# The last four down matrices of each layer by halves of their columns, and the late keys and values one turn earlier

## Chip, cores and metric

One core of a Trainium2 chip. The metric is the device time of one launch in microseconds (us), the median of three runs. Engines: PE is TensorE, DVE is VectorE, ACT is ScalarE, POOL is GpSimd, SP is SyncE, whose queue issues nearly all loads.

## What is computed

A trunk of two layers on 256 tokens of width 1024, all in float32. Layer 0 mixes tokens by a convolution module, layer 1 by multi-head latent attention (MLA). Each layer then attends to 256 memory tokens with 4 heads, and ends with a mixture of 32 experts in 4 groups of 8. A final RMSNorm follows. The parts that the change touches:

```python
def hierarchical_moe(h, ...):                     # weights: gate, up (32, 1024, 256), down (32, 256, 1024)
    ...                                           # top 1 group, top 2 of its 8 experts: combine[token, expert]
    y = jnp.zeros_like(xt)
    for e in range(N_EXPERTS):
        he = jax.nn.silu(xt @ w_gate[e]) * (xt @ w_up[e])
        y = y + combine[:, e:e + 1] * (he @ w_down[e])

def mem_cross_attention(h, mem_n, wq, wkv, wo):   # keys and values depend on the memory alone
    k, v = jnp.split(mem_n @ wkv, 2, axis=-1)
    ...

h = h + hierarchical_moe(rms_norm(h, norm_ffn[i]), ...)
...
return rms_norm(h, final_norm)
```

## The kernel before

Every engine runs a program written out by hand, and they meet at semaphores. All large weights pass through one **ring** of 12 units of 1 MB in SBUF (`ring`, a unit is 2048 floats on each of 128 partitions). SP loads unit after unit in a fixed order; before unit i it waits until the last use of unit i - 12 (`last_tile`, `slot_free`, `unit_used`). PE waits for a unit at `landed` or `wait_unit`. All results of PE go through 8 PSUM banks, each a named tile: `filled` counts those that PE has filled, and the owner (`dve` or `act`) counts those that it has copied away.

**A sweep** over the experts of a layer has four turns, one for each group of 8 experts, worked as two quads of 4 experts side by side in 32 columns each. The code overlaps turns: a `prologue`, three `turn` parts, and an `epilogue`. On PE a part runs: transposes of the scatter matrices (`puts`), gate and up of quad 1, transposes of its hidden values (`mid(0)`), the downs of quad 0 (`downs(0)`), their scatter to the tokens (`scatter(0)`), then `mid(1)`, `downs(1)` and `scatter(1)`, with the gather and the gate and up of the next turn in between. `downs(q)` makes two tiles, `yd{q}_0` and `yd{q}_1`, for the halves of 512 of the output columns; DVE copies the first to `yslot`, ACT the second. `scatter(q)` multiplies each half by the scatter matrices into four tiles `sc{q}_{half}_{token tile}`, and DVE adds each to the residual `h` (L1491). A float32 matmul shows as two records in the trace.

In the epilogue each `down` unit of quad 1 is one DMA of 1 MB, 8 KB in a row on each partition. SP may issue these four when the gate matmuls of the last turn's quad 1 are done (`half_used`).

**Late keys and values.** Some memory keys and values of layer 1 are made in layer 0's sweep, ahead of the halves of `scatter(1)`: `LATE` says which in which turn. A key unit takes one unit of the ring (L1893), the value pair two (L1882). ACT keeps the results at the end of its part (`late_kept`), and PE waits for this at the end of the turn.

**The end.** In ACT's program a layer's sweep is followed by a load of the table for Sqrt (`load_table(ACT.Sqrt)`, L900). After layer 1 ACT makes, for each of the two token tiles, the square sum of the residual (L892) and Sqrt (L894), DVE the reciprocal and the scaling by the final gain (L1644, L1645), and SP stores the tile (L810). In layer 0 the MLA's transposes and loads come after the sweep (L1677, L622).

## Time and profile before

| | |
|---|---|
| three runs, us | 947.24, 942.84, 944.94 (median 944.94) |
| the profiled execution, us | 945.67, span 943.8 |
| busy, share of the span | PE 88%, weight loads 55%, DVE 35%, ACT 19%, POOL 4% |
| mean granted TensorE clock | 0.958 |
| read from HBM | 262.53 MB, 279 GB/s over the span |
| chain that ended last | PE 52%, DMA 27%, DVE 15%, ACT 2% |

A timeline row gives the start, the busy time, engine, line, operation, tiles, shapes and the number of merged instructions, and in brackets the idle time before it and who ended that. The chain of waits follows the last instruction back to what released it, step by step. A landing is the moment at which a DMA's semaphore is raised. PEclk is the granted TensorE clock as a share of 2.4 GHz; 1.2 GHz is 0.50.

### The profile page before, as it was taken

What the parts mean: (1) busy time and instruction counts of PE and PEld (TensorE: products, weight loads), DVE (VectorE), ACT (ScalarE), POOL (GpSimd) and SP (SyncE); (2) the same over time, 40 slices, a digit from 0 to 9 for tenths busy, and PEclk for the clock granted to TensorE, in tenths of its full rate; (3) what the DMA queues carried; (4) which work ended last, traced back from release to release, by engine and by line L of the source; (5) the groups of instructions that cost most, each with busy time, mean ns of one, the idle gap of its engine ahead of it and who ended that gap; (6) DMA issues with size and microseconds to landing.
All of it is one profiled execution on the core that took longest, in us unless ns stands there. A gap on an engine that the chain in (4) does not pass through costs nothing.

```text
span 943.8 us, 12652 instructions
## 1 busy us (share of the span) xinstructions
PE 835.1 (88%) x5194; PEld 517.5 (55%) x5194; DVE 325.9 (35%) x802; ACT 183.9 (19%) x445; POOL 36.9 (4%) x69
## 2 busy tenths in 40 slices
PE   8999999999998788876989999999998986787777
PEld 7888545685475454533544456558746553443332
DVE  3999983112242012121122346210315211222024
ACT  5201023111211011000013436420312110100112
POOL 3200000000000000000000006400000000000000
PEclk9999999999999899888999999999999998988999
DMA  9897433644559999999999460354434799999994
GB/s 311 222 365 237 128 119 133 215 142 164 192 182 376 412 420 421 411 421 413 421 400 387 159 210 1 136 225 151 148 120 139 302 422 421 420 422 422 422 421 175
DMA packets 75418, 264.45 MB, mean 280 GB/s; under 512 B 9134, under 2 KB 34736, under 8 KB 50780
## 3 DMA queue, kind: packets, MB, share of 16 engines
q1 hardware_dynamic: 75134, 262.91, 72.1%
q8 instruction: 43, 0.70, 0.3%
q10 hardware_dynamic: 222, 0.68, 0.2%
q14 instruction: 19, 0.16, 0.0%
HBM read 262.53 MB, written 1.05 MB: 279 GB/s over the span
## 4 chain that ended last, share of the span: by engine, by line
PE 52%; DMA 27%; DVE 15%; ACT 2%; issue 1%; POOL 1%; SPq 1%; POOLq 0%; DVEq 0%; ACTq 0%
DMA ring<-in_moe_w_up_dram 14%; DMA ring<-in_moe_w_down_dram 12%; PE bank L1705 12%; DVE scratch L1264 10%; PE bank L1693 7%; PE bank L1925 7%; PE bank L1960 4%; PE bank L1905 3%; PE bank L1975 2%; PE bank L2084 2%; PE bank L1805 2%; PE bank L2059 2%; PE bank L1893 1%; PE bank L1784 1%; PE bank L1882 1%; PE bank L2106 1%
## 5 line engine op out<-in xcount | busy, mean ns | idle before, releaser
L1925 PE MATMUL bank<-ring,scratch 128*32 128x256 f32 x1840 | 134.0, 417 | 41.2 <-DMA ring<-in_moe_w_up_dram 35.9
L1925 PEld LDWEIGHTS bank<-ring,scratch 128*32 128x32 f32 x1840 | 66.8, 120 | 105.2 <-DMA ring<-in_moe_w_up_dram 48.3
L1705 PE MATMUL bank<-ring,hT 128*128 128x512 f32 x256 | 110.6, 593 | 0.0
L1960 PE MATMUL bank<-ring,scratch 128*32 128x512 f32 x512 | 70.1, 696 | 36.8 <-DMA ring<-in_moe_w_down_dram 27.4
L1264 DVE SCALAR_TENSOR_TENSOR scratch<-scratch,prmT 128x256 f32<-128x256 f32 x232 | 97.2, 488 | 0.0
L878 ACT ACTIVATE scratch<-bank 128x512 f32<-128x512 f32 (+3 forms) x82 | 42.8, 524 | 201.5 <-PE bank L1960 96.3
L1705 PEld LDWEIGHTS bank<-ring,hT 128*128 128x128 f32 x256 | 48.6, 190 | 59.6 <-issue 58.8
L1476 DVE TENSOR_TENSOR scratch<-scratch,bank 128x256 f32<-128x256 f32 x16 | 6.7, 421 | 189.5 <-ACT scratch L1030 154.2
L1905 PEld LDWEIGHTS bank<-scratch,xhat 128*128 128x128 f32 x512 | 60.5, 196 | 8.0 <-issue 6.2
L1491 DVE TENSOR_TENSOR h<-h,bank 128x512 f32<-128x512 f32 x64 | 44.0, 688 | 60.0 <-PE bank L1975 59.6
L1905 PE MATMUL bank<-scratch,xhat 128*128 128x128 f32 x512 | 62.4, 281 | 1.7 <-DVE rt L1422 1.7
L1960 PEld LDWEIGHTS bank<-ring,scratch 128*32 128x32 f32 x512 | 20.1, 125 | 75.2 <-issue 71.5
L1975 PE MATMUL bank<-scratch 128*128 128x512 f32 x128 | 58.8, 600 | 0.0
L1693 PE MATMUL bank<-hT,ring 128*128 128x256 f32 x256 | 55.7, 380 | 0.8 <-DVE hT L1217 0.8
L1742 PE MATMUL bank<-hT,ring 128*128 128x256 f32 x256 | 55.7, 379 | 0.6 <-DVE hT L1217 0.6
L1693 PEld LDWEIGHTS bank<-hT,ring 128*128 128x128 f32 x256 | 48.5, 190 | 7.6 <-DVE hT L1217 1.1
L1742 PEld LDWEIGHTS bank<-hT,ring 128*128 128x128 f32 x256 | 48.5, 190 | 7.3 <-issue 0.8
L1225 DVE TENSOR_TENSOR h<-h,bank 128x512 f32<-128x512 f32 x16 | 11.0, 688 | 102.3 <-PE bank L1705 102.3
L1975 PEld LDWEIGHTS bank<-scratch 128*128 128x128 f32 x128 | 23.3, 190 | 32.0 <-issue 27.7
L1030 ACT ACTIVATE scratch<-bank 128x256 f32<-128x256 f32 x16 | 6.1, 383 | 170.6 <-PE bank L1925 170.6
L1480 DVE COPY scratch<-bank 128x512 f32<-128x512 f32 x16 | 11.1, 691 | 77.9 <-PE bank L1960 77.9
L1023 ACT ACTIVATE scratch<-bank,prmT 128x128 f32<-128x128 f32 x64 | 18.2, 368 | 78.4 <-PE bank L1905 78.4
(223 smaller groups left out, 887.0 us busy)
## 6 DMA issues: line engine op xcount, KB each, us to landing
ring<-in_moe_w_down_dram SPq DMA_DIRECT2D x64, 1024.0 KB, 16.4
ring<-in_moe_w_gate_dram SPq DMA_DIRECT2D x59, 1024.0 KB, 15.3
ring<-in_moe_w_up_dram SPq DMA_DIRECT2D x56, 1024.0 KB, 18.7
ring<-in_xa_wkv_dram SPq DMA_DIRECT2D x16, 1024.0 KB, 13.5
ring<-in_conv_w_in_dram SPq DMA_DIRECT2D x8, 1024.0 KB, 10.0
ring<-in_xa_wq_dram SPq DMA_DIRECT2D x8, 1024.0 KB, 7.3
ring<-in_xa_wo_dram SPq DMA_DIRECT2D x8, 1024.0 KB, 5.5
ring<-in_conv_w_out_dram SPq DMA_DIRECT2D x4, 1024.0 KB, 6.3
```

Of the source, the lines that this page charges most:

```text
L878: return nc.scalar.activation(dst, src, ACT.Copy)
L1264: ins = v.scalar_tensor_tensor(out=acc, in0=taps, scalar=w, in1=acc, op0=ALU.mult, op1=ALU.add)
L1491: copied_at(v.tensor_tensor(c, c, b[:, :], ALU.add), pl, name)
L1693: ins = mm(b[:, q * T:(q + 1) * T], lhsT=w[:, k, q * P:(q + 1) * P], rhs=src[:, k, :], start=(k == 0), stop=(k == KD - 1))
L1705: ins = mm(b[:, :], lhsT=src[:, k, t * P:(t + 1) * P], rhs=unit(u0 + k // 4, 4, HALF)[:, k % 4, :], start=(k == 0), stop=(k == KD - 1))
L1742: ins = mm(b[:, part * T:(part + 1) * T], lhsT=w[:, k, c:c + P], rhs=hT[:, k, :], start=(k == 0), stop=(k == KD - 1))
L1805: ins = mm(b[:, c * T:(c + 1) * T], lhsT=xv[l][:, m, hd * XHD + c * P:hd * XHD + (c + 1) * P], rhs=xprobT[:, hd % 2, m * T:(m + 1) * T], s ...
L1905: ins = mm(b[:, k * P:(k + 1) * P], lhsT=xhat[:, t, c:c + P], rhs=pick[:, t, q * P:(q + 1) * P], start=(t == 0), stop=(t == TT - 1))
L1925: ins = mm(b[e * SLOTS:(e + 1) * SLOTS, half * FF:(half + 1) * FF], lhsT=xg[:, k, q * QUAD + e, :], rhs=w[e][:, k, :], start=(half == k == ...
L1960: ins = mm(bs[f][e * SLOTS:(e + 1) * SLOTS, :], lhsT=hmidT[:, c, e * SLOTS:(e + 1) * SLOTS], rhs=w[e][:, c, f * HALF:(f + 1) * HALF], star ...
L1975: filled(mm(b[:, :], lhsT=put[:, q, t, :], rhs=yslot[:, q, f * HALF:(f + 1) * HALF], start=True, stop=True))
L2059: ins = mm(b[:, :], lhsT=hT[:, k, t * P:(t + 1) * P], rhs=unit(i, 4, HALF)[:, k % 4, :], start=(k == 0), stop=(k == KD - 1))
```

## The change

The last four down matrices of each layer (quad 1 of the epilogue, in the first sweep `a` only) are loaded by eight DMAs: the first halves of the columns of all four, then the second halves (`load_last_downs`). The first halves count on a semaphore of their own. In `downs(1)` of the epilogue PE waits for the first halves, makes `yd1_0`, scatters it (`scatter(q, [0])`), and then waits for the second halves and makes `yd1_1`; the order of the tiles in the epilogue follows (`LAST_QUAD`). The final norm of layer 1 squares each half of a token tile by itself: four squares of 512 columns, an Identity that puts the first half's sum over D plus epsilon into a bias, and Sqrt with this bias. Of the late work, keys 0 and 1 are in the first turn, both value tiles in the second, and none in the third.

```diff
--- before.py
+++ after.py
@@ -93,6 +93,9 @@
 NEXT_TURNS = {"ga0_0", "ga0_1", "gu0", "ga1_0", "ga1_1"}
 PARTS = {"prologue": [x for x in TURN_TILES if x[0] in NEXT_TURNS], "turn": TURN_TILES,
          "epilogue": [x for x in TURN_TILES if x[0] not in NEXT_TURNS]}
+
+LAST_QUAD = [("yd1_0", "dve"), ("sc1_0_0", "dve"), ("sc1_0_1", "dve"), ("yd1_1", "act"), ("sc1_1_0", "dve"), ("sc1_1_1", "dve")]
+PARTS["epilogue"] = PARTS["epilogue"][:-len(LAST_QUAD)] + LAST_QUAD
 OWNERS = ("dve", "act", "mid", "ga_dve", "ga_act")
 
 
@@ -226,11 +229,11 @@
     U_MOE0 = U_XK1_3 + 1
     HOMES, UP_HOMES = (5, 8), QUAD
 
-    LATE = ([("key", 0)], [("key", 1)], [("value", 0), ("value", 1)])
-    LATE_UNITS = (1, 1, 2)
+    LATE = ([("key", 0), ("key", 1)], [("value", 0), ("value", 1)], [])
+    LATE_UNITS = (2, 2, 0)
     U_LATE = [U_MOE0 + len(FIRST_UNITS) - HOMES[0] + 3 * EG * (k + 1) + sum(LATE_UNITS[:k]) for k in range(3)]
-    U_XK = [[U_XK0 + j for j in range(4)], [U_LATE[0], U_LATE[1], U_XK1_2, U_XK1_3]]
-    U_XV1.append(U_LATE[2])
+    U_XK = [[U_XK0 + j for j in range(4)], [U_LATE[0], U_LATE[0] + 1, U_XK1_2, U_XK1_3]]
+    U_XV1.append(U_LATE[1])
     U_XV = [[U_XK0 + 4, U_XK0 + 6], U_XV1]
     U_DOWN = U_MOE0 + 3 * E - HOMES[0] + sum(LATE_UNITS)
     U_UQ = U_DOWN + N_MLA_DOWN
@@ -489,6 +492,7 @@
             b.unit0 = U_MOE[l] % RING
             b.first_use = [1 if i < b.unit0 else 0 for i in range(RING)]
             b.shifted = sem(f"slots_shifted{l}")
+            a.first_halves_landed = sem(f"first_halves_landed{l}")
             for s, tag in ((a, ""), (b, "more_")):
                 s.l, s.turns, s.parts_of, s.bank0 = l, TURNS, ALL_TILES, 0
                 s.more = s is b
@@ -707,6 +711,17 @@
                 sp.dma_start(dst, src).then_inc(s.landed[slot % RING], 16)
 
 
+            def load_last_downs(s, slot, free):
+
+                for f in range(NH):
+                    for e in range(QUAD):
+                        if f == 0:
+                            free(e)
+                        src = A["moe_w_down"][s.l, (TURNS - 1) * EG + QUAD + e].rearrange("(p k) n -> p k n", p=P)
+                        dst = unit(slot + e, FF // P, D)
+                        landed = s.first_halves_landed if f == 0 else s.landed[(slot + e) % RING]
+                        sp.dma_start(dst[:, :, f * HALF:(f + 1) * HALF], src[:, :, f * HALF:(f + 1) * HALF]).then_inc(landed, 16)
+
             AT_HEADS = f"mo_{H // 2 - 1}"
             home_free = [{7: [(0, f"xo0_{XH - 1}"), (1, f"xo0_{XH - 1}"), (2, f"cout_{NH - 1}_{TT - 1}"), (3, f"xo0_{XH - 1}")],
                           11: [(4, "lr0")]},
@@ -722,7 +737,7 @@
                     ring_units += [(x, k) for x in TURN_UNITS[len(s.homes) - UP_HOMES if k == 0 else 0:-len(FIRST_UNITS)]]
                     ring_units += [(x, k + 1) for x in FIRST_UNITS]
                     if s.late:
-                        ring_units += [(x, 0) for x in LATE[k][:1]]
+                        ring_units += [(x, 0) for x in LATE[k] if x != ("value", 1)]
                     if k == TURNS - 2:
                         ring_units += [(x, k + 1) for x in EPILOGUE_UNITS]
                     elif k == s.written - 1:
@@ -742,6 +757,9 @@
                         values(1, 1)
                         in_two = 1
                         continue
+                    if what == EPILOGUE_UNITS[-QUAD] and group == TURNS - 1:
+                        load_last_downs(s, s.unit0 + i, lambda e: slot_free(s.unit0 + i + e))
+                        return
                     slot_free(s.unit0 + i)
                     load_expert(s, what, group, s.unit0 + i)
 
@@ -777,9 +795,16 @@
                         sp.wait_ge(used, pl.value(count))
                         load_expert(s, TURN_UNITS[u], turn + 1, first + n1 + u)
                 pl = Place(s, "epilogue", repeat=repeat)
-                for u in range(RING, len(EPILOGUE_UNITS)):
+
+                def before_unit(u):
                     used, count = unit_used(pl, TURN_UNITS[u - RING])
                     sp.wait_ge(used, pl.value(count))
+
+                if repeat is None:
+                    load_last_downs(s, first + n1 + RING, lambda e: before_unit(RING + e))
+                    return
+                for u in range(RING, len(EPILOGUE_UNITS)):
+                    before_unit(u)
                     load_expert(s, TURN_UNITS[u], TURNS - 1, first + n1 + u)
 
             def moe(l):
@@ -1169,9 +1194,21 @@
             cross(1)
             route(1)
             moe(1)
-            for t in range(TT):
-                act.wait_ge(dve_freed, Place(sweeps[1][0], "epilogue").freed(f"sc1_{NH - 1}_{t}")[0])
-                rms(7, h[:, t, :], t, xhat[:, t, :])
+            for f in range(NH):
+                for t in range(TT):
+                    act.wait_ge(dve_freed, Place(sweeps[1][0], "epilogue").freed(f"sc1_{f}_{t}")[0])
+                    c = stat[:, 15 + t:16 + t]
+                    sums = stat[:, 58 + t:59 + t] if f else c
+                    n_steps += 1
+                    nc.scalar.activation(xhat[:, t, f * HALF:(f + 1) * HALF], h[:, t, f * HALF:(f + 1) * HALF], ACT.Square,
+                                         accum_out=sums).then_inc(act_step, 1)
+                    act.wait_ge(act_step, n_steps)
+                    if f:
+                        nc.scalar.activation(c, sums, ACT.Sqrt, bias=c, scale=1.0 / D).then_inc(rms_ready, 1)
+                    else:
+                        n_steps += 1
+                        nc.scalar.activation(c, c, ACT.Identity, bias=stat[:, 63:64], scale=1.0 / D).then_inc(act_step, 1)
+                        act.wait_ge(act_step, n_steps)
 
 
 
@@ -1848,14 +1885,15 @@
                 def filled(ins):
                     ins.then_inc(s.sem["filled"], 1)
 
-                def landed(what):
+                def landed(what, wait=True):
 
                     u = (FIRST_UNITS if pl.part == "prologue" else TURN_UNITS).index(what)
                     i = s.unit0 + at + u
                     slot = i % RING
                     a_turn = 16 * GU // RING if pl.part == "turn" and not written else 0
                     a_repeat = 0 if pl.repeat is None else 16 * 3 * E // RING
-                    pe.wait_ge(s.landed[slot], pl.value((16 * (i // RING + 1 - s.first_use[slot]), a_turn, a_repeat)))
+                    if wait:
+                        pe.wait_ge(s.landed[slot], pl.value((16 * (i // RING + 1 - s.first_use[slot]), a_turn, a_repeat)))
                     return slot
 
                 def gate_up_weights(what, q, e, half):
@@ -1885,7 +1923,10 @@
 
                 def late_key(j):
                     b = banks[LATE_BANK]
-                    ready_at(pe, pl, [], ["yd1_1"])
+                    if ("key", j) == LATE[pl.turn][0]:
+                        ready_at(pe, pl, [], ["yd1_1"])
+                    else:
+                        pe.wait_ge(late_kept, j)
                     wait_unit(pe, U_XK[1][j])
                     w = unit(U_XK[1][j], KD, 256)
                     for q in range(2):
@@ -1953,17 +1994,25 @@
 
                 def downs(q):
                     bs = ready_at(pe, pl, [f"yd{q}_{f}" for f in range(NH)], [f"ht{q}"])
-                    w = [unit(landed(("down", q, e, 0)), FF // P, D) for e in range(QUAD)]
+                    in_halves = q and pl.part == "epilogue" and pl.repeat is None
+                    w = [unit(landed(("down", q, e, 0), wait=not in_halves), FF // P, D) for e in range(QUAD)]
                     for f in range(NH):
+                        if in_halves and f == 0:
+                            pe.wait_ge(s.first_halves_landed, 16 * QUAD)
+                        elif in_halves:
+                            for e in range(QUAD):
+                                landed(("down", q, e, 0))
                         for c in range(FF // P):
                             for e in range(QUAD):
                                 ins = mm(bs[f][e * SLOTS:(e + 1) * SLOTS, :], lhsT=hmidT[:, c, e * SLOTS:(e + 1) * SLOTS],
                                          rhs=w[e][:, c, f * HALF:(f + 1) * HALF],
                                          start=(c == 0), stop=(c == FF // P - 1), skip_group_check=True)
                         filled(ins)
-
-                def scatter(q):
-                    for f in range(NH):
+                        if q and pl.part == "epilogue" and f == 0:
+                            scatter(q, [0])
+
+                def scatter(q, halves=range(NH)):
+                    for f in halves:
                         if q and written and s.late and f < len(LATE[pl.turn]):
                             kind, j = LATE[pl.turn][f]
                             if kind == "key":
@@ -1994,7 +2043,7 @@
                 if pl.part == "turn":
                     gate_up(0)
                     gather(1)
-                scatter(1)
+                scatter(1, [1] if pl.part == "epilogue" else range(NH))
                 if pl.part == "epilogue" and pl.repeat is None:
                     pe.wait_ge(s.sem["dve"], pl.value(pl.freed("sc0_0_1")))
                     keep_warm(banks[pl.bank("sc0_0_1")], 3)
```

## Rows read from the trace of the kernel before

**Rows 1.** The page's part 2: busy tenths and rates in 40 slices of the span.
```profile
PE   8999999999998788876989999999998986787777
...
DMA  9897433644559999999999460354434799999994
GB/s 311 222 365 237 128 119 133 215 142 164 192 182 376 412 420 421 411 421 413 421 400 387 159 210 1 136 225 151 148 120 139 302 422 421 420 422 422 422 421 175
```

**Rows 2.** The chain of waits, layer 0's last turn: start us, us, what.
```profile
456.89 6.87 PE bank L1882 x16
...
478.15 0.33 SPq L707
...
479.47 12.74 DMA ring<-in_moe_w_down_dram
...
492.35 5.33 PE bank L1960 x32
497.68 3.63 PE bank L1975 x8
```

**Rows 3.** The chain of waits at the end of layer 1.
```profile
906.98 21.95 DMA ring<-in_moe_w_down_dram
...
935.52 0.70 DVE h L1491
```

**Rows 4.** Timelines of PE, ACT and DVE, 905 to 944 us.
```profile
919.18 5.34 PE L1960 MATMUL bank<-ring,scratch 128*32 128x512 f32 x32 [4.26 <-DMA ring<-in_moe_w_down_dram]
...
929.07 3.64 PE L1960 MATMUL bank<-ring,scratch 128*32 128x512 f32 x32 [0.69 <-DMA ring<-in_moe_w_down_dram]
932.64 3.70 PE L1975 MATMUL bank<-scratch 128*128 128x512 f32 x8
...
928.41 0.38 ACT L878 ACTIVATE scratch<-bank 128x256 f32<-128x256 f32 x1 [3.24 <-PE bank L1951]
932.76 0.60 ACT L878 ACTIVATE scratch<-bank 128x512 f32<-128x512 f32 x1 [3.97 <-PE bank L1960]
933.81 1.28 ACT L900 ACT_TABLE_LOAD   x1 [0.45 <-issue]
935.11 0.20 ACT L900 ACTIVATE stat<-stat 128x1 f32<-128x1 f32 x1
936.30 1.06 ACT L892 ACTIVATE xhat<-h 128x1024 f32<-128x1024 f32 x1 [1.00 <-DVE h L1491]
937.27 0.19 ACT L892 ACTIVATION_READ_ACCUMULATOR xhat<-h 128x1 f32 x1
937.49 0.29 ACT L894 ACTIVATE stat<-stat 128x1 f32<-128x1 f32 x1
...
931.05 0.69 DVE L1480 COPY scratch<-bank 128x512 f32<-128x512 f32 x1 [2.17 <-PE bank L1960]
933.80 0.69 DVE L1491 TENSOR_TENSOR h<-h,bank 128x512 f32<-128x512 f32 x1 [2.06 <-PE bank L1975]
```

**Rows 5.** Windows: per stretch each engine's busy time, then PEclk, DMA share, GB/s.
```profile
920.00:925.00 5.00, 5.00 (x30) 1.44 (x23) 0.69 (x1) 0.42 (x1) 0.00 (x0) 0.71 1.01 421
495.00:500.00 5.00, 5.00 (x26) 1.86 (x19) 1.75 (x3) 1.90 (x3) 0.00 (x0) 0.87 1.08 378
```

**Rows 6.** Timelines of PE and ACT in layer 0.
```profile
341.07 7.11 PE L1925 MATMUL bank<-ring,scratch 128*32 128x256 f32 x128
...
353.23 5.15 PE L1960 MATMUL bank<-ring,scratch 128*32 128x512 f32 x32 [4.61 <-DMA ring<-in_moe_w_down_dram]
...
506.78 1.63 ACT L913 ACTIVATE hT<-bank,prmT 128x256 f32<-128x256 f32 x4 [6.60 <-PE bank L1677]
```

**Rows 7.** Line L892 over the whole span: duration ns min/median/max.
```profile
L892 ACT ACTIVATE scratch<-scratch x4: 399/462/523, 518.4 to 528.3; 128x384 f32<-128x384 f32 x2, 128x256 f32<-128x256 f32 x2
```

**Rows 8.** The chain of waits, layer 0's first turn.
```profile
337.31 15.79 DMA ring<-in_moe_w_down_dram
```

**Rows 9.** Line L705's loads into hT: us from issue to landing, min/median/max.
```profile
DMA to landing us min/median/max: 4.8/4.8/4.9
```

## The prediction

> **What bounds the kernel now.** I read the page's forty slices first [rows 1]. In the two stretches in which the experts are swept (layer 0 from about 300 to 500 us, layer 1 from about 740 to 930 us) the DMA row stands at 9 and the rate at 400 to 422 GB/s, while PE is at 7 to 9. So a sweep lasts as long as its bytes, and PE adds time only behind the last landing. The chain of waits says what follows that landing. In layer 0 the last down matrix lands at 492.21, then come 5.33 us of down matmuls and 3.63 us of scatters, to 501.31 [rows 2]. In layer 1 it lands at 928.93 [rows 3], and 14.9 us follow to the end of the span at 943.8: downs, scatters, additions, and the final norm on ScalarE and VectorE. The timelines of the engines in that tail [rows 4] give the durations for the rest.
>
> Two things in these rows decide the case. First, at the landing of 928.93 PE has only just become ready: the copy of hidden values that the last downs also need runs from 928.41 to 928.79 [rows 4]. The downs of the first quad could begin only when their own weights landed, at 919.18, and took 5.34 us against 3.64 for the second quad [rows 4]; the granted clock is 0.71 of full in 920 to 925 [rows 5], which is part 1.2 and part 2.4 GHz, after 4.26 us of waiting. Second, ScalarE's load of the Sqrt table, 933.81 to 935.09, now runs beside the scatters, and the small activation behind it ends at 935.31, ahead of the 936.22 at which the first residual tile is ready [rows 3, 4].
>
> **Part 1: first halves land early.** The last four megabytes take 928.93 - 919.18 = 9.75 us. With their first halves in front, these are there at about 924.1. PE can't use them: it waits for the copy that ends at 928.79. With the 0.14 us from a landing to the first matmul (928.93 to 929.07 [rows 3, 4]) taken for every wait of PE, the last downs start at 928.93 instead of 929.07. Gain 0.14 us, not 4.9. The split makes pieces of 2 KB out of pieces of 8 KB. The nearest row with 2 KB pieces is the one in which the MLA weights follow, 378 GB/s against 421 [rows 5]. By it the second halves land 9.75 x (421/378 - 1) = 1.1 us later, at 930.0; at an unchanged rate not later at all. Both are hidden, since PE asks for them at 933.5 (below). Four more DMA issues on SP are free: the last of the four now comes at 906.98 [rows 3], 12 us before the stream reaches these bytes. Behind them in SP's queue stand only the MLA loads (layer 0) and the output (layer 1).
>
> **Part 2: the first half's scatter moves ahead of the second half's matmuls.** PE works in order, so it now waits for VectorE's copy of the first half. For layer 1: 16 of the 32 records, 1.82 us. The copy starts 1.98 us after the downs do (931.05 - 929.07) and takes 0.69 [rows 4], so 930.91 to 931.60, and PE starts the scatter at 931.74. Two additions are 0.86 us apart ((935.52 - 933.80)/2 [rows 3, 4]), so two scatters take PE 1.72: 933.46. Second-half downs, 1.82: 935.28. ScalarE's copy starts 0.05 us later and takes 0.60: 935.93. The scatter of the second half starts at 936.07. An addition starts 1.16 us after its scatter (933.80 - 932.64 [rows 4]): 937.23 and 938.09 for the last two, before 935.52 and 936.38. **Cost 1.7 us**: two copies in a row (0.9 and 0.8 us of idle PE) where each hid behind matmuls. If PE's clock falls over these gaps, it costs up to 1.7 us more (5.34 - 3.64); the gap of 0.69 us ahead of 929.07 brought no slow downs [rows 4], so I count nothing for it.
>
> **Part 3: the final norm by halves.** The table load stands in ScalarE's program behind the copy of the second half. That copy now ends at 935.93 instead of 933.36, so with the same 0.45 us ahead of it [rows 4] the load runs 936.38 to 937.66 and its activation ends at 937.88. All four squares stand behind it, also those of the first halves, whose input is ready 3 us before. A square of 512 columns: the row has 0.52 us for 384 and 0.40 for 256 [rows 7], so 0.63, and the read of the sum starts 0.09 before its end (as 937.27 in a square of 1.06 begun at 936.30). So square 0.54, read 0.19, Identity 0.29 (taken from the Sqrt of the same shape [rows 4]), two waits of 0.03: 1.08 us per token tile, and two tiles run 937.91 to 940.07. Then square and read of a second half, 0.76: the first Sqrt starts at 940.83, before at 937.49 [rows 4]. From there the order of work is the old one, and VectorE's two scalings of 1.28 set the end. **Layer 1 ends 3.3 us later**, 1.7 of it from part 2 and 1.6 from here. Bounds for this part: were the work on the first halves hidden, it would give back 0.4 us; with a low clock on top the tail would be near +5.
>
> The Trainium skill, ScalarE: Activation LUTs, section What ACT_TABLE_LOAD costs, counts about 1.38 us of drain with each load, 2.66 in all. The row has 1.28 with 0.45 ahead of it [rows 4]. By the page the tail would be 0.9 us longer, by the row it is as worked out.
>
> **Part 4: late keys and values.** The bytes of layer 0 stay the same, in another order. Two value tiles of 6.87 us on PE leave the third turn [rows 2], and the pattern of the third turn moves to the second as it stands. PE can't keep what it gains in the third turn: it then waits for the first quad's downs, which land 9.75 us ahead of 492.21, at 482.46. From there layer 0 repeats layer 1: 9.75 us to the last downs (919.18 to 928.93) and 7.14 to the last scatters (928.93 to 936.07), 1.72 for these: 501.07, before 501.31. **Gain 0.2 us**: the slow downs move from the second quad, where they are on the path, to the first, where they lie beside the stream, and that pays for part 2. The table load of this layer stays hidden, as ScalarE's next work starts at 506.78 [rows 6]. The first turn gets both keys. SP then waits for the second key ahead of the first quad's last down, and for the next gates ahead of the second quad's. The first key is done at 337.31 [rows 8]. Scatters, the second key (taken as a value's 6.87 [rows 2]), scatters, transposes (0.5) and gates (half of 7.11 [rows 6]) follow: 337.31 + 1.72 + 6.87 + 1.72 + 0.5 + 3.6 = 351.7. The stream has work until 353.10 + 2.5 = 355.6, since the down that landed at 353.10 [rows 8] has one more megabyte ahead of it. That is 3.9 us of cover; the third turn of before has 482.46 - 478.15 = 4.3 [rows 2], and its DMA share does not fall [rows 1]. Cost nothing; up to 2 us if that cover is gone.
>
> **Sum.** 3.3 - 0.2 = +3.1 us. The profiled execution took 945.67 us (span 943.8 and 1.9 around it): it becomes 948.8. The median of the three runs is 0.7 lower, 944.94, so I forecast 948.0.
>
> **Rivals.** (A) Not slower: the head start is used. If the first quad's downs run at 2.4 GHz, PE is ready 1.7 us earlier, and only halves let it start then. That is worth 1.6 us in each layer: 3.1 - 3.2 = -0.1, 944.8 us. Against it: long waits ahead of downs went with slow ones at 919.18, 353.23 and 492.35 [rows 2, 4, 6]. For it: the slow stretch covers only a part of them (0.71 [rows 5]). It decides if the first quad's downs take under 4 us. (B) Slower: Identity isn't in the table that Sqrt is in. Then one load goes ahead of the first Identity and one ahead of the first Sqrt, 2 x 1.28 and some waiting, all on the path: 950.7. It decides as soon as a load shows up behind the one at the end. For it: no Identity runs in this kernel, so no row excludes it. Against it: Square runs under several tables and no load of a table stands at its own line [rows 7].
>
> The Trainium skill, ScalarE: Activation LUTs, section Table sets: the hidden batching unit, says that cheap functions such as identity are in every set. This speaks against (B); no run here shows it yet.
>
> (C) Slower: the stream breaks. It decides once SP issues a quad's last four downs less than 2.3 us before the queue is empty (4.8 us from issue to landing for a lone megabyte [rows 9], less 2.5 of moving it). The first turn's cover is 3.9 us, and a low clock during the keys takes most of it. Price 2 to 5 us over one or two turns: about 951. (D) The change doesn't do what it says, in that the first halves are there but nobody can take them: for the downs that is part 1 of the forecast.
>
> **How the numbers follow.** Forecast as worked out (+1.5 to +4.7): 0.62. (A): 0.15. (B): 0.08. (C): 0.10. Anything else: 0.05, mostly below. The likeliest gives 948.0. The range leaves out the upper part of (C) and the rest, and takes in (A) with the 0.4 given back: 943.9 to 951.5. Half a per cent, 4.7 us, is about what a measurement here can tell from no change. Faster than 940.2: 0.05, the rest. Slower than 949.7: all of (B), most of (C) and a low clock in the tail, 0.21. Within: 0.74.
>
> **What would show it.** Part 1: the last downs wait for ScalarE's copy and not for a DMA. Part 2: about 0.9 us of idle PE between the two halves, released by VectorE's copy, in both layers. Part 3: ACT_TABLE_LOAD starts near 936.4 with no square ahead of it, four squares follow in a row, and the first Sqrt starts 4.9 us after the end of ScalarE's last copy. Part 4: both keys in the first turn, DMA share 1.0 throughout, and layer 0's scatters over within 1 us of 501. The forecast is wrong if a square runs ahead of the table load, if the last downs start over 1 us earlier, or if the DMA share drops in a sweep.

## The result, and the profile after

The changed kernel takes 949.96 us (median of 9 runs, 947.41 to 953.01), beside 944.37 before; the ratio is 1.0064 with a 95% interval of 1.0045 to 1.0083. That is 6.0 us more by the ratio, 4.3 to 7.8 by its interval. Forecast were 948.0, in a range of 943.9 to 951.5, and +3.1 us. The direction and the range hold; the likeliest case, a move of less than half a per cent, does not. The profiled execution took 947.41 us, the shortest of the nine, with a span of 945.5.

The page's part 2 has the same picture as [rows 1], in the DMA engines and the rates:

```profile
DMA  9797333644459999999999550453434799999993
GB/s 307 218 369 234 132 120 133 210 146 178 183 209 374 401 421 420 412 421 422 421 391 369 168 189 1 163 216 133 176 110 169 314 421 421 420 421 422 422 410 121
```

The windows over most of each sweep, and the one of [rows 5] (busy time by engine, then PEclk, DMA share, GB/s):

```profile
300.00:480.00 180.00, 148.60 (x1276) 84.78 (x1274) 30.36 (x66) 18.32 (x48) 0.00 (x0) 0.93 1.02 417
740.00:920.00 180.00, 139.07 (x1324) 74.54 (x1318) 34.08 (x71) 17.28 (x47) 0.00 (x0) 0.91 0.98 407
920.00:925.00 5.00, 5.00 (x26) 1.77 (x18) 1.83 (x3) 0.60 (x1) 0.00 (x0) 0.85 1.05 387
```

The stream does not break in either sweep. At 920 to 925 it runs at 387 GB/s, not 421. The bytes are the same as before and only the pieces differ, 2 KB and not 8 KB.

PE in layer 1's tail, which answers to [rows 4]:

```profile
917.26 5.34 PE L2007 MATMUL bank<-ring,scratch 128*32 128x512 f32 x32 [4.17 <-DMA ring<-in_moe_w_down_dram]
922.53 3.70 PE L2024 MATMUL bank<-scratch 128*128 128x512 f32 x8
...
926.97 1.92 PE L2007 MATMUL bank<-ring,scratch 128*32 128x512 f32 x16 [0.52 <-DVE h L1528]
929.70 1.98 PE L2024 MATMUL bank<-scratch 128*128 128x512 f32 x4 [0.81 <-DVE scratch L1517]
931.62 1.92 PE L2007 MATMUL bank<-ring,scratch 128*32 128x512 f32 x16
934.26 1.98 PE L2024 MATMUL bank<-scratch 128*128 128x512 f32 x4 [0.72 <-ACT scratch L903]
```

The last quad's downs start 9.71 us behind the first quad's (forecast 9.75), released by an engine and not by a DMA. Between the two halves stand gaps of 0.81 us (VectorE's copy) and 0.72 us (ScalarE's copy). No downs behind 926.97 are slow. VectorE's last addition of the first quad, and ScalarE in the same tail:

```profile
926.26 0.69 DVE L1528 TENSOR_TENSOR h<-h,bank 128x512 f32<-128x512 f32 x1 [0.17 <-PE bank L2024]
...
926.49 0.38 ACT L903 ACTIVATE scratch<-bank 128x256 f32<-128x256 f32 x1 [3.24 <-PE bank L1992]
933.61 0.60 ACT L903 ACTIVATE scratch<-bank 128x512 f32<-128x512 f32 x1 [6.73 <-PE bank L2007]
934.66 1.28 ACT L925 ACT_TABLE_LOAD   x1 [0.45 <-issue]
935.95 0.20 ACT L925 ACTIVATE stat<-stat 128x1 f32<-128x1 f32 x1
936.18 0.63 ACT L1203 ACTIVATE xhat<-h 128x512 f32<-128x512 f32 x1
...
936.94 0.29 ACT L1210 ACTIVATE stat<-stat 128x1 f32<-128x1 f32 x1
...
938.34 0.63 ACT L1203 ACTIVATE xhat<-h 128x512 f32<-128x512 f32 x1
...
939.10 0.29 ACT L1207 ACTIVATE stat<-stat 128x1 f32<-128x1 f32 x1
```

ScalarE's copy of the hidden values ends at 926.87 and VectorE's addition at 926.95, and PE starts at 926.97: the trace names the addition as what released it. The table load follows the late copy, every square follows the table load, and the first Sqrt (939.10) comes 12.13 us behind the start of the last downs; before it was 8.42 (937.49 - 929.07). From the first quad's downs to the end of the span it is 945.5 - 917.26 = 28.2 us, before 943.8 - 919.18 = 24.6. **Layer 1's tail is 3.6 us longer**, forecast 3.3.

The chain of waits in layer 0, which answers to [rows 2]:

```profile
354.91 3.64 PE bank L2007 x32
...
481.04 5.34 PE bank L2007 x32
...
497.38 0.61 ACT scratch L903
...
498.03 1.98 PE bank L2024 x4
500.02 1.94 PE bank L1698 x6
501.95 2.78 issue
504.73 3.42 PE bank L1714 x16
```

With both keys in the first turn PE waits only 0.77 us for the next downs (354.91), before 4.61 ([rows 6], 353.23). In the last turn the downs of the first quad take 5.34 us, as forecast, and the scatters end at 500.02, 18.98 us behind the start of these downs; before it was 501.31 - 482.50 = 18.81. But then comes an "issue" gap of 2.78 us, where before it was 1.85 (503.25 to 505.10), and the MLA's transposes start 504.73 - 481.04 = 23.7 us behind these downs, before 505.10 - 482.50 = 22.6. **Layer 0's tail is 1.1 us longer**, forecast 0.2 shorter. The two tails make 4.7 us.

The same places in the kernel before, with ScalarE's last copy in layer 0's sweep:

```profile
482.50 3.64 PE L1960 MATMUL bank<-ring,scratch 128*32 128x512 f32 x32 [0.52 <-ACT scratch L878]
...
497.74 0.60 ACT L878 ACTIVATE scratch<-bank 128x512 f32<-128x512 f32 x1 [7.32 <-PE bank L1960]
...
505.10 2.44 PE L1677 MATMUL bank<-ident,h 128*128 128x128 f32 x16 [1.85 <-issue]
```

### The profile page after: what moved, and what is told of

It is laid out like the page before. It is cut to its first block, busy times and chain, and to the rows that moved or that the text cites. A ratio compares the mean times of both kernels' runs of the same rounds, so it can differ in the third digit from the quotient of the medians.

```text
span 945.5 us, 12668 instructions
## 1 busy us (share of the span) xinstructions
PE 834.7 (88%) x5194; PEld 517.7 (55%) x5194; DVE 325.9 (34%) x802; ACT 185.3 (20%) x451; POOL 37.0 (4%) x69
## 4 chain that ended last, share of the span: by engine, by line
PE 51%; DMA 27%; DVE 15%; ACT 2%; issue 2%; POOL 1%; SPq 1%; POOLq 0%; ACTq 0%; DVEq 0%
DMA ring<-in_moe_w_up_dram 14%; DMA ring<-in_moe_w_down_dram 12%; PE bank L1742 12%; DVE scratch L1301 10%; PE bank L1730 7%; PE bank L1966 7%; PE bank L2007 5%; PE bank L1946 3%; PE bank L2024 3%; PE bank L2133 2%; PE bank L1842 2%; PE bank L2108 1%; PE bank L1821 1%; PE bank L1934 1%; PE bank L1920 1%
## 5 line engine op out<-in xcount | busy, mean ns | idle before, releaser
L1966 PE MATMUL bank<-ring,scratch 128*32 128x256 f32 x1840 | 140.5, 433 | 44.5 <-DMA ring<-in_moe_w_up_dram 34.6
L2007 PE MATMUL bank<-ring,scratch 128*32 128x512 f32 x512 | 65.0, 650 | 30.4 <-DMA ring<-in_moe_w_down_dram 20.5
L1730 PE MATMUL bank<-hT,ring 128*128 128x256 f32 x256 | 55.7, 380 | 0.8 <-DVE hT L1254 0.8
## 6 DMA issues: line engine op xcount, KB each, us to landing
ring<-in_moe_w_up_dram SPq DMA_DIRECT2D x56, 1024.0 KB, 19.1
ring<-in_moe_w_down_dram SPq DMA_DIRECT2D x16, 512.0 KB, 14.3
```

The costliest lines, as they stand in the source:

```text
L1730: ins = mm(b[:, q * T:(q + 1) * T], lhsT=w[:, k, q * P:(q + 1) * P], rhs=src[:, k, :], start=(k == 0), stop=(k == KD - 1))
L1966: ins = mm(b[e * SLOTS:(e + 1) * SLOTS, half * FF:(half + 1) * FF], lhsT=xg[:, k, q * QUAD + e, :], rhs=w[e][:, k, :], start=(half == k == ...
L2007: ins = mm(bs[f][e * SLOTS:(e + 1) * SLOTS, :], lhsT=hmidT[:, c, e * SLOTS:(e + 1) * SLOTS], rhs=w[e][:, c, f * HALF:(f + 1) * HALF], star ...
```

## The experiments

All times are ratios to the kernel before, run on the same chip. "Way" is the time from the end of ScalarE's last copy in layer 0's sweep to the first transpose of the MLA; "tail 0" runs from the start of the first quad's last-turn downs to that transpose, "to MLA" from the same downs to the MLA's query projection of the second token tile (537.27 before), "tail 1" from the first quad's downs of layer 1 to the end of the span; all four from the one profile of each kernel. "Us" is the ratio on 944.5. In the warmed kernel before, the first quad's downs of layer 0 are themselves put off by the warming matmuls (they start at 486.38), so the two times that start there are left out.

| kernel | ratio (95%) | us | way | tail 0 | to MLA | tail 1 |
|---|---|---|---|---|---|---|
| before | 1 |  | 6.76 | 22.6 | 54.8 | 24.6 |
| changed | 1.0064 (1.0045 to 1.0083) | +6.0 | 6.75 | 23.7 | 55.7 | 28.2 |
| changed, again | 1.0071 (1.0052 to 1.0091) | +6.7 | 6.70 | 24.2 | 56.3 | 28.1 |
| late work only | 0.9980 (0.9966 to 0.9995) | -1.9 | 6.67 | 21.0 | 51.9 | 25.0 |
| without the late work | 1.0045 (1.0029 to 1.0061) | +4.3 | 6.80 | 22.1 | 54.1 | 28.2 |
| table load early | 1.0045 (1.0029 to 1.0061) | +4.3 | 6.76 | 23.7 | 55.9 | 26.8 |
| whole norm | 1.0038 (1.0025 to 1.0051) | +3.6 | 6.72 | 23.7 | 55.7 | 26.3 |
| scatters together | 0.9975 (0.9961 to 0.9989) | -2.4 | 6.74 | 20.8 | 51.7 | 25.3 |
| changed, warmed | 1.0049 (1.0032 to 1.0067) | +4.6 | 6.72 | 22.0 | 58.0 | 26.5 |
| before, warmed | 1.0055 (1.0037 to 1.0073) | +5.2 | 6.70 |  |  | 26.4 |
| no warming behind | 1.0057 (1.0037 to 1.0076) | +5.4 | 6.69 | 23.3 | 55.3 | 28.2 |
| scatters together, quiet queue | 0.9954 (0.9938 to 0.9969) | -4.3 | 5.09 | 19.1 | 50.1 | 25.0 |
| best of layer 1 | 0.9959 (0.9943 to 0.9975) | -3.9 | 6.75 | 21.2 | 52.2 | 23.8 |
| both | 0.9940 (0.9918 to 0.9963) | -5.7 | 5.06 | 19.1 | 50.0 | 23.7 |

**The changed kernel again.**

> The changed kernel once more, unaltered. Its two tails account for 4.7 us of the 5.6 us by which the medians differ: in layer 1 the way from the start of the first quad's last-turn downs to the end of the span went from 24.7 to 28.2 us, in layer 0 the way from the same downs to the MLA's transposes from 22.6 to 23.7 us, most of it a gap of PE ahead of these transposes (1.85 us before, 2.78 after). Theory T (the tails are all): layer 1's tail is 28.2 us again, median ratio to before 1.004 to 1.006. Rival C (the stream breaks, or the low clock comes in the sweeps or the tail): a profile of another execution shows a tail over 29 us, or the DMA share below 0.97 somewhere in a sweep. Rival G (the gap ahead of layer 0's transposes is chance): it comes back near 1.9 us.

Tail 1 and the gap ahead of the transposes (2.73 us) came back, so neither is chance. The stream is whole again, and in the tail only the first quad's downs are slow, as before. The profile of the first comparison was a lucky one elsewhere: its stretch from layer 0's transposes to layer 1's first-quad downs took 412.5 us, against 414.1 before and 414.0 here.

**Late work only.** `LATE` as in the change, the rest as before.

> Before, with only the late keys and values moved (both keys in the first turn, values in the second, none in the third); downs and norm as before. Theory T: layer 1 unchanged (24.7 us tail); in layer 0 the slow downs move to the first quad, the second quad's take 3.64 instead of 5.33 us, so the kernel is 1.7 us faster, 942.7. Rival C (moving the late work costs the sweep): slower than before by 2 us or more, with the first turn's stream broken or more low clock in turns 1 and 2.

```profile
481.07 5.13 PE L1963 MATMUL bank<-ring,scratch 128*32 128x512 f32 x32 [4.56 <-DMA ring<-in_moe_w_down_dram]
...
491.07 3.64 PE L1963 MATMUL bank<-ring,scratch 128*32 128x512 f32 x32 [1.02 <-DMA ring<-in_moe_w_down_dram]
...
502.04 2.00 PE L1677 MATMUL bank<-ident,h 128*128 128x128 f32 x16 [1.76 <-issue]
```

As theory T has it: 5.13 us of downs in the first quad, 3.64 in the second, and a gain of 1.4 us by the medians (943.01 and 944.40) and 1.9 by the ratio. Moving the late work is a gain, small but clear of 1, and rival C falls.

**Without the late work.** The changed kernel with `LATE` as before.

> The changed kernel, with the late keys and values where they were before. Theory T: layer 1's tail 28.2 us as in the changed kernel; in layer 0 PE is ready for the second quad at 490.5, and the first halves are there (487.5), so the head start is used: downs begin 1.7 us earlier than before, scatters end 1.8 us earlier. Sum +3.6 - 1.8 = +1.8 us, 946.2. Rival C: as the moved late work is what costs, this kernel gives back 4 us or more of the 5.6.

```profile
481.65 3.64 PE L2004 MATMUL bank<-ring,scratch 128*32 128x512 f32 x32 [1.02 <-DMA ring<-in_moe_w_down_dram]
...
489.66 1.92 PE L2004 MATMUL bank<-ring,scratch 128*32 128x512 f32 x16 [0.52 <-DVE h L1528]
...
503.70 2.90 PE L1714 MATMUL bank<-ident,h 128*128 128x128 f32 x16 [2.83 <-issue]
```

Here PE reaches the first quad's downs warm, and it uses the head start: the last downs begin 8.01 us behind the first quad's, where the whole matrices took 9.85 (492.35 - 482.50). The forecast for these steps holds, and yet the kernel is 4.3 us slower, not 1.8, and its tail 0 is only 0.5 us shorter than before. The gap ahead of the transposes is 2.83 us. So what was missing in my sum lies in the kernels with interleaved scatters and not in the late work; what the change gains by moving it (1.9 us alone) vanishes with the interleaving.

**Table load early.** In the changed kernel, layer 1 only:

```diff
+                if pl.part == "epilogue" and pl.repeat is None and l == 1:
+                    load_table(ACT.Sqrt)          # behind ScalarE's copy of the first quad
```

> The changed kernel, with layer 1's load of the Sqrt table behind the ScalarE copy of the first quad (some 3 us of idle time there) instead of behind that of the second. Theory T: the squares start 1.5 us earlier (0.45 us behind the last copy instead of 1.28 + 0.2 + 0.45), layer 1's tail 26.7 us, and the kernel is 1.5 us faster than the changed one. Rival (the table load lies beside the scatters also in the changed kernel): no difference.

Tail 1 fell by 1.4 us to 26.8 (expected 26.7). The table load is on the path in the changed kernel. That is read from the tail; the intervals of the two ratios overlap.

**Whole norm.** The changed kernel with one square for each token tile.

> The changed kernel with the final norm as before (a whole square for each token tile). Theory T: the table load is still behind the late ScalarE copy and ends when the residual is ready, so the first Sqrt starts 10.4 us behind the last downs instead of 12.1; layer 1's tail 26.5 us, the kernel 1.7 us faster than the changed one, 948.5. Rival (the halves of the norm hide work): slower than the changed kernel by 0.4 us or more.

Tail 1 fell by 1.9 us, to 26.3 (expected 26.5), and the ratio is 2.4 us below the changed kernel's, with intervals that overlap. Halving the norm costs where it should save, as all its squares stand behind the table load.

**Scatters together.** The changed kernel with halves loaded and the norm in halves, but both halves of the downs first and the four scatters behind them:

```diff
-                        if q and pl.part == "epilogue" and f == 0:
-                            scatter(q, [0])
...
-                scatter(1, [1] if pl.part == "epilogue" else range(NH))
+                scatter(1)
```

> The changed kernel without part 2: loads in halves, norm in halves, late work moved, but both halves of the downs first and the four scatters behind them. Theory T: no gaps of PE for the two copies, the table load beside the scatters again; the first Sqrt starts about 9.2 us behind the start of the last downs (12.1 in the changed kernel, 8.4 before), plus up to 1 us by which the second halves may land behind the first half's matmuls. Layer 1's tail 25.3 to 26.3 us; layer 0 1.7 us shorter than before less what the gap ahead of the MLA's transposes takes. Sum 944.5 to 945.5, 5 to 6 us less than the changed kernel. Of the gap ahead of the transposes (1.8 us in kernels with whole loads, 2.7 to 2.8 in those with halves): it stays at 2.8 if the loads or the longer code make it, and falls to 1.8 if the moved scatter does.

```profile
917.10 5.34 PE L2005 MATMUL bank<-ring,scratch 128*32 128x512 f32 x32 [4.29 <-DMA ring<-in_moe_w_down_dram]
...
926.81 3.64 PE L2005 MATMUL bank<-ring,scratch 128*32 128x512 f32 x32 [0.52 <-DVE h L1526]
```

and ScalarE:

```profile
931.57 1.28 ACT L923 ACT_TABLE_LOAD   x1 [0.46 <-issue]
...
936.01 0.29 ACT L1205 ACTIVATE stat<-stat 128x1 f32<-128x1 f32 x1
```

The table load is beside the scatters again, and the first Sqrt starts 9.20 us behind the last downs. The kernel is 8.4 us faster than the changed one and 2.4 us faster than before, where 5 to 6 us and no gain on before were expected. Its gap ahead of the transposes is 1.83 us, although the loads are those of the changed kernel. So the interleaved scatter makes the longer gap, and not the loads.

**Warming.** Five matmuls on a free bank ahead of the first quad's downs in the last turn, in the changed kernel and in the one before:

```diff
                 mid(0)
+                if pl.part == "epilogue" and pl.repeat is None:
+                    ready_at(pe, pl, ["sc0_0_1"], ["ht0"])
+                    keep_warm(banks[pl.bank("sc0_0_1")], 5)
                 downs(0)
```

> The changed kernel, with 5 warming matmuls (10 records) ahead of the first quad's downs in each layer's last turn, in PE's wait for their weights. Theory H (the low clock in the first quad's downs is what keeps PE from using the head start): these downs take 3.64 instead of 5.34 us, the last downs start 8.1 instead of 9.7 us after them, layer 1's tail is 26.6 instead of 28.2 us and layer 0 gains the same, together 3.2 us less than the changed kernel, about 947. Rival (the warming does not raise the clock, or delays the downs): tail 28 us or more.

> The control of that: the same warming matmuls in the kernel before. Theory H: PE is ready 1.7 us earlier in layer 1, but the whole matrices land when they did, so the last downs start 9.75 us behind the first quad's as before and the tail is 24.5 to 24.7 us. In layer 0 PE is late when it comes to these matmuls, and they cost 0 to 1.2 us. Sum 0 to +1.2 us. Rival (the clock is what sets the tail in both): 1.6 us faster than before.

PE in layer 1's tail, changed and warmed:

```profile
919.62 3.64 PE L2007 MATMUL bank<-ring,scratch 128*32 128x512 f32 x32 [1.99 <-DMA ring<-in_moe_w_down_dram]
...
927.64 1.92 PE L2007 MATMUL bank<-ring,scratch 128*32 128x512 f32 x16 [0.52 <-DVE h L1528]
```

and before, warmed:

```profile
922.95 3.64 PE L1960 MATMUL bank<-ring,scratch 128*32 128x512 f32 x32 [0.29 <-DMA ring<-in_moe_w_down_dram]
...
932.85 5.34 PE L1960 MATMUL bank<-ring,scratch 128*32 128x512 f32 x32 [2.40 <-DMA ring<-in_moe_w_down_dram]
```

Theory H holds for the tails: with fast downs in the first quad the changed kernel starts the last downs 8.02 us later, not 9.71. In the kernel before, PE then waits 2.40 us for the whole matrices, and the slow downs come back in the last quad (5.34 us), so its tail grows from 24.6 to 26.4. But the time moved little in the first (+4.6 us, where 3.2 less than in the changed kernel were expected) and 5.2 us the wrong way in the second (expected 0 to 1.2). The chain of waits of the changed and warmed kernel in layer 0 says where it went:

```profile
498.51 1.93 PE bank L1698 x6
500.44 2.75 issue
503.19 1.78 PE bank L1714 x14
504.98 3.71 issue
508.69 0.49 PE bank L1714 x2
```

A second "issue" pause of 3.71 us stands in the middle of the transposes, between their 14th and 15th record; the warmed kernel before has one of 3.64 at the same place, and no other kernel here has one. Both have ten more records of PE ahead of it. PE waits for no semaphore there, but a packet of the queue q8, whose kind in the profile is "instruction", falls into it. What this queue carried between 503.2 and 508.7 us (packets, MB, share):

```profile
q8 instruction: 1, 0.02, 1.3%
```

The packet lies at 506.1, and in the warmed kernel before one lies at 508.3; in both PE goes on 2.6 us later (508.69 and 510.82). In the ten other profiles with full queues a packet of q8 comes at the same distance, 2.8 to 3.0 us behind the first transpose, and PE runs on through it. So the pause looks like a wait for code, needed earlier here because of the ten records. That was not tried and stays open. With it the sums come out inside the intervals: in the changed and warmed kernel the tails lose 1.7 us each and the pause takes 3.7 back; in the warmed kernel before the tail grows by 1.8 and the pause adds 3.6, and 5.2 are measured.

**No warming behind layer 0's scatters.** From the table, the "way" is the same in all kernels with full queues. This one takes PE's 6 warming records away from inside it (`and s.l == 1` on the condition of `keep_warm`).

> The changed kernel without the 3 warming matmuls (6 records, 1.94 us) behind layer 0's last scatters. In all ten profiles so far the MLA's transposes start 6.67 to 6.80 us behind the end of ScalarE's copy of the second half, whatever PE does in between. Theory W (what counts is the last wait of PE's program ahead of the branch that skips the second sweep: from there it takes 6.7 us to the first instruction behind it, and the work of PE lies inside this time): the transposes still start 6.7 us behind the copy, and the gap ahead of them grows from 2.75 to 4.7 us; the kernel takes as long as the changed one or up to 1.5 us longer, from more low clock. Rival (the gap follows PE's last matmul, as it stands in the trace): the gap stays at 2.75, the transposes start 4.8 us behind the copy and the kernel is 1.9 us faster.

The copy and the transposes:

```profile
498.65 0.60 ACT L903 ACTIVATE scratch<-bank 128x512 f32<-128x512 f32 x1 [6.73 <-PE bank L2007]
```

```profile
505.94 3.56 PE L1714 MATMUL bank<-ident,h 128*128 128x128 f32 x16 [4.66 <-issue]
```

505.94 - 499.25 = 6.69 us, and the gap is 4.66. Theory W holds: PE's end of work doesn't matter here. Nor does the end of VectorE's last addition, from which it is 3.1 us to the transposes before (502.04 to 505.10) and 4.0 in the changed kernel (500.75 to 504.73). The time that stays fixed is the one from ScalarE's last copy, which releases the last wait that holds PE ahead of the branch over the second sweep. That the branch makes this time is argued, as no run takes the branch away.

**A quiet queue.** The kernel with scatters together, and one line on SP:

```diff
+            wait_filled(sp, "n4_3")               # MLA's transposes done
             for n in range(3):
                 load(U_UQ + n, ...)
```

> The kernel without the interleaved scatter (halves loaded, norm in halves, late work moved), and SP holds back the MLA's loads but the first three until the transposes behind layer 0's sweep are done, so that the DMA queues are empty while PE takes its branch. Theory F (the 6.7 us is code of PE coming in through DMA queues that are full of weights): it falls to 4 us or less, the gap of 1.83 us ahead of the transposes goes, and the kernel is 1.5 to 2 us faster than the one without the interleaved scatter, 941.4. Rival (the 6.7 us is the branch itself): unchanged 6.7 us, and the time is the same or longer, as the held-back weights may come late.

The window in which the branch is taken, and PE:

```profile
500.00:502.00 2.00, 1.82 (x7) 0.87 (x6) 0.34 (x1) 0.00 (x0) 0.00 (x0) 1.00 0.03 10
```

```profile
499.45 2.10 PE L1697 MATMUL bank<-causal,ident 128*128 128x384 f32 x6
501.73 2.01 PE L1713 MATMUL bank<-ident,h 128*128 128x128 f32 x16 [0.18 <-issue]
```

With the DMA queues nearly empty (share 0.03, in the same place 1.04 to 1.08 in the kernel that it is made from) the way is at most 5.09 us and the gap 0.18. So at least 1.6 us of the way are spent because weights fill the queues. The packets of q8 say where: in the twelve profiles with full queues one comes 3.7 to 3.9 us behind ScalarE's copy, and the first transpose 2.9 to 3.0 us behind the packet; here it comes 1.4 us behind the copy. The 4 us that I expected did not come.

The Trainium skill, Runtime: NRT & Kernel Launch, section Instruction fetch mechanics, says that a taken branch whose target is not in the part of the program already on the engine waits for a DMA that brings it. The runs agree as far as they go: a fixed way over the branch, with an instruction packet in it, shorter when the DMA engines are free. Whether the target here lies outside that part no run shows. The 1.85 us of "issue" behind 503.25, in the same chain as [rows 2], was the sign that the stage behind the branch need not follow PE's last work; the prediction took no account of it.

**Best of layer 1.** Scatters together, whole norm, early table load, and warming in layer 1 alone.

> What the runs so far point to: late keys and values moved, last downs loaded in halves and used in halves, all four scatters behind both halves, warming matmuls ahead of the first quad's downs in layer 1 alone, layer 1's Sqrt table loaded behind ScalarE's first copy, and the final norm as before. Theory: in layer 0 as without the interleaved scatter; in layer 1 the last downs start 8.1 us behind the first quad's, PE then waits for the second halves until about 10.9, the first Sqrt starts at 17.5 (18.9 without the interleaved scatter) and the tail is 23.9 us (24.6 before, 25.3 without the interleaved scatter). 1.4 us faster than that kernel and 3.5 us faster than before, 940.9. Rival (the wait for the second halves brings the low clock to the second half's downs): tail 25 us or more.

```profile
915.13 3.64 PE L1998 MATMUL bank<-ring,scratch 128*32 128x512 f32 x32 [0.35 <-DMA ring<-in_moe_w_down_dram]
...
923.21 1.92 PE L1998 MATMUL bank<-ring,scratch 128*32 128x512 f32 x16 [0.59 <-DVE h L1519]
925.85 1.92 PE L1998 MATMUL bank<-ring,scratch 128*32 128x512 f32 x16 [0.71 <-DMA ring<-in_moe_w_down_dram]
```

The last downs start at 8.08, PE waits 0.71 us for the second halves, and tail 1 is 23.8 us. The last downs end 12.6 us behind the first quad's (925.85 + 1.92 - 915.13), before 13.5 (929.07 + 3.64 - 919.18): with a fast first quad and the scatters together the halves pay, and tail 1 is 0.8 us shorter than before.

**Both.** The last two together, with one warming matmul instead of three behind layer 0's scatters.

> The version with all edits that helped in layer 1 (halves loaded, scatters together, warming ahead of the first quad's downs, table load early, whole norm), plus the held-back MLA loads, and one warming matmul instead of three behind layer 0's last scatters. With the loads held back the transposes came 5.1 us behind ScalarE's copy, right behind the third warming matmul, so 5.1 is an upper bound of the way over the branch with empty queues. Theory F with a short way: the transposes start 3.7 to 4.5 us behind the copy, and the kernel is 2 to 3 us faster than the version with full queues, about 939. Rival (5.1 is the way itself): a gap of PE of about 1.4 us opens again and the start stays 5.1 us behind the copy; time about 940.5.

```profile
499.58 0.81 PE L1690 MATMUL bank<-causal,ident 128*128 128x384 f32 x2
501.83 2.01 PE L1706 MATMUL bank<-ident,h 128*128 128x128 f32 x16 [1.44 <-issue]
```

ScalarE's last copy ends at 496.77. The way is 501.83 - 496.77 = 5.06 us, with a gap of 1.44 opened in front: the rival is right, 5.1 us is the way with empty queues. The kernel is 5.7 us faster than before (3.5 to 7.7), at 940.72 us. Its interval overlaps with those of the two kernels that it is made from.

## Why the prediction was right or wrong

**Part 1, the head start that PE can't use: right.** 9.71 us against 9.75, released by an engine. The engine is another than named: VectorE's last addition ends 0.1 us behind ScalarE's copy and is what PE waits for last. The warmed kernel and the one without the late work show the other side: with a fast first quad the head start of 1.7 us is there. Rival (A) had the mechanism right, but its condition isn't met in the changed kernel. Its price of 1.6 us a layer held in the tails of the warmed kernel (1.7 each); that this kernel is still 4.6 us slower than before goes with the second pause of 3.71 us. The rate with 2 KB pieces was 387 GB/s, between my bounds of 378 and 421.

**Part 2, two copies in a row: right in layer 1.** Gaps of 0.81 and 0.72 us (forecast 0.9 and 0.8), no slow downs. The additions of the second half start 8.45 us behind the last downs; forecast were 937.23 - 928.93 = 8.30.

**Part 3, the table load and the norm: right.** ACT_TABLE_LOAD stood 7.69 us behind the last downs (forecast 7.45), no square ahead of it, four in a row behind it, 1.08 us for each of the first two, and the first Sqrt at 12.13 (11.90). The difference of 0.24 us is a sum: two scatters by themselves take PE 1.92 us (929.70 to 931.62) where I had taken 1.72, from the start of the second half's downs to ScalarE's copy it is 1.99 us and not 1.87, and the first scatter starts 0.08 us earlier than worked out (2.73 us behind the downs, not 2.81). Moving the load gave 1.4 us back, whole squares 1.9. The row's 1.28 with 0.45 ahead of it held again (1.28 and 0.45). The Trainium skill, ScalarE: Activation LUTs, section What ACT_TABLE_LOAD costs, counts 1.38 us of drain beside the load. They don't show here: the small activation starts at 935.95, right at the load's end.

**Part 4, layer 0: this is the step that failed.** "501.07, before 501.31. Gain 0.2 us" took the end of PE's scatters for the point from which the next stage counts, and put the way from there to the transposes at nothing new. The scatters did end there, within 0.4 us (18.98 us behind the first quad's downs, forecast 18.61). But the MLA's transposes start 6.7 us behind ScalarE's last copy, in all kernels with full queues, and PE's work lies inside that time. That copy ended 15.8 us behind the first quad's downs before (498.34 - 482.50), 14.3 with the late work moved alone, and 16.9 in the changed kernel (497.98 - 481.04), since the interleaved copy and scatters stand ahead of it; with the scatters together it is 14.0. The measured step is +1.1 us instead of -0.2. It also hides a larger sum: moving the late work by itself is worth 1.9 us (0.5 to 3.2), which the interleaving eats. The keys and values themselves cost nothing, as forecast: the DMA share is 1.02 over the sweep, and PE still reaches the next downs 0.77 us before they land.

**Sum.** 3.6 + 1.1 = 4.7 us against a measured 6.0 (4.3 to 7.8). The columns "to MLA" and "tail 1" together say how far such sums carry. In the five kernels without the interleaved scatter and without warming in layer 0 they give -2.5 (late work only), -2.4 (scatters together), -3.5 (best of layer 1), -4.3 (quiet queue) and -5.7 (both), and measured are -1.9, -2.4, -3.9, -4.3 and -5.7. In the changed kernel and four of its variants they give 1.0 to 1.7 us less than is measured (4.5 against 6.0, 5.0 against 6.7), inside the intervals but always on one side; in the changed and warmed kernel they give 0.5 us more (5.1 against 4.6). The longer gap goes with a lower clock behind it: the sixteen transpose records take 2.90 to 3.42 us in four of the five kernels with a gap of 2.7 to 2.8 us and no second pause, and 2.00 and 2.01 us with late work only and with scatters together (gaps of 1.76 and 1.83), though 2.44 in the kernel before with its gap of 1.85. Whether that, or executions with more low clock than the profiled one, makes the rest stays open.

**Rivals.** (B) is out: the table loads by line are as before, six by hand and twelve in front of new functions, none at L1210 where the Identity stands. The Trainium skill's rule that cheap functions are in every set (ScalarE: Activation LUTs, section Table sets: the hidden batching unit) agrees with the trace. (C) is out: SP's cover in the first turn was enough. The chances put 0.21 on slower by over half a per cent, mostly for (B) and (C), and the path through the branch was in none of the cases. That 949.96 lies in the range is in part luck: the range reached up to 951.5 for a low clock in the tail and a broken stream, and neither came; the 2.9 us by which the ratio passes the forecast of 3.1 come for 1.3 from the way over the branch, for 0.3 from the size of layer 1's terms, and for the rest, 1.3, from what stays open.

## What to carry to other kernels

Splitting a transfer pays only from the moment at which its reader is ready, so look first at what releases the reader now. Before moving work ahead of other work on an engine that runs in order, list each wait that it brings forward, and each instruction on other engines (a table load here) that stands behind the copy that now comes later. Where a program branches, ask from where the stage behind the branch counts: here it was the last wait in front of it, and not the last matmul.

## What was not expected of the hardware

- From the last wait of PE's program ahead of the branch to the first instruction behind it: 6.67 to 6.80 us in twelve profiles with full DMA queues, with and without the six warming records inside it, and 5.06 and at most 5.09 us in the two with nearly empty ones.
- With ten more records on PE a pause of 3.64 and 3.71 us stood in the middle of a run of transposes, at the same record in two different kernels, and a packet of the instruction queue lay in it each time, 2.6 us ahead of its end.
- Warming matmuls ahead of one group can bring the low clock to the next: in the kernel before, they made the first quad's downs fast (3.64 us) and the last quad's slow (5.34 instead of 3.64), as the wait moved in front of these.
